# Rows for the experts gathered in two parts of 256 slots

**Trace summary.** How to read it: one execution, slowest core, us unless ns; L and a number is a source line. 1 busy time by engine, 2 the same in 40 slices (tenths; PEclk the granted TensorE clock), 3 DMA queues, 4 the chain that set the end, 5 groups by cost and what they waited for, 6 DMA issues and landing times.

```text
span 2072.5 us, 28682 instructions
## 1 busy us (share of the span) xinstructions
PE 1980.5 (96%) x10495; PEld 1210.9 (58%) x10496; DVE 1218.4 (59%) x2017; ACT 525.4 (25%) x620; POOL 60.8 (3%) x119
## 2 busy tenths in 40 slices
PE   5789999999999999999999999999999999999998
PEld 2468888888888888877887433333333333333332
DVE  2459989998989898988975233332233333333223
ACT  4242434243434434344555100000000000000000
POOL 0000000000000000001000000000000000000000
PEclk9999999999999999999999999999999999999999
DMA  9985585868685858697854999999999799999997
GB/s 356 348 274 166 176 254 183 259 186 240 192 250 175 273 165 265 183 336 253 301 207 203 367 425 426 428 426 426 425 428 426 302 420 426 425 427 427 425 425 323
DMA packets 293261, 654.10 MB, mean 316 GB/s; under 512 B 13580, under 2 KB 188080, under 8 KB 260576
## 3 DMA queue, kind: packets, MB, share of 16 engines
q1 hardware_dynamic: 284240, 626.87, 80.8%
q0 software_dynamic: 8016, 26.40, 3.9%
q10 hardware_dynamic: 960, 0.23, 0.1%
HBM read 642.81 MB, written 10.65 MB: 315 GB/s over the span
## 4 chain that ended last, share of the span: by engine, by line
PE 28%; DMA 24%; DVE 1%; issue 0%; ACT 0%; SPq 0%; DVEq 0%; ACTq 0%
DMA wt<-in_moe_w_down 24%; PE bank L2127 9%; PE bank L2101 7%; PE bank L1919 7%; PE bank L2074 2%; PE bank L2081 1%; PE bank L2044 1%; PE bank L1978 0%; DVE x L1659 0%; DVE x1l L1507 0%; PE bank L2111 0%; PE bank L1859 0%; ACT xgT L948 0%; DVE onehot L1578 0%; DVE x L1431 0%
## 5 line engine op out<-in xcount | busy, mean ns | idle before, releaser
L2101 PE MATMUL bank<-wt,xe 128*64 128x512 f32 x1984 | 448.7, 597 | 34.2 <-DMA wt<-in_moe_w_up 26.2
L1799 PE MATMUL bank<-hTh,whi 128*128 128x256 f32 (+1 forms) x1232 | 394.0, 340 | 0.0
L1800 PE MATMUL bank<-hTl,whi 128*128 128x256 f32 (+1 forms) x1232 | 388.0, 335 | 0.0
L2101 PEld LDWEIGHTS bank<-wt,xe 128*64 128x64 f32 x1984 | 133.1, 136 | 320.7 <-issue 246.2
L1667 DVE SCALAR_TENSOR_TENSOR gsil<-gtanh,bank 128x256 f32<-128x256 f32 x32 | 13.5, 421 | 424.9 <-ACT gtanh L959 424.9
L1799 PEld LDWEIGHTS bank<-hTh,whi 128*128 128x128 f32 x1232 | 233.5, 189 | 26.3 <-issue 2.7
L1800 PEld LDWEIGHTS bank<-hTl,whi 128*128 128x128 f32 x1232 | 233.6, 190 | 23.5
L2127 PE MATMUL bank<-wt,hdn 128*64 128x512 f32 x1024 | 231.8, 598 | 2.1 <-DVE hdn L1672 0.6
L1806 PE MATMUL bank<-hTh,wlo 128*128 128x256 f32 (+1 forms) x1232 | 225.3, 335 | 0.0
L1659 DVE TENSOR_TENSOR x<-x,bank 128x512 f32<-128x512 f32 x256 | 161.5, 684 | 87.5 <-PE bank L2074 87.5
L1806 PEld LDWEIGHTS bank<-hTh,wlo 128*128 128x128 f32 x1232 | 191.8, 190 | 23.7
(11 more groups left out here) (321 smaller groups left out, 2003.6 us busy)
## 6 DMA issues: line engine op xcount, KB each, us to landing
wt<-in_moe_w_gate SPq DMA_DIRECT2D x62, 2048.0 KB, 23.3
wt<-in_moe_w_up SPq DMA_DIRECT2D x62, 2048.0 KB, 24.6
wt<-in_moe_w_down SPq DMA_DIRECT2D x62, 2048.0 KB, 20.7
raw<-in_ssm_w_in SPq DMA_DIRECT2D x77, 1024.0 KB, 5.8
raw<-in_ada_w SPq DMA_DIRECT2D x70, 1024.0 KB, 6.4
raw<-in_ssm_w_out SPq DMA_DIRECT2D x32, 1024.0 KB, 5.8
fr<-in_ada_w SPq DMA_DIRECT2D x18, 1024.0 KB, 12.7
bc<-cum_d POOLq DMA_DIRECT2D x32, 512.0 KB, 5.2
```

The costliest lines, as they stand in the source:

```text
L1799: pe.matmul(bank[:, 0:width], wh[:, k, :], hTh[:, k, 0:width], start=(k == 0), stop=False)
L1800: last = pe.matmul(bank[:, 0:width], wh[:, k, :], hTl[:, k, 0:width], start=False, stop=False)
L2101: last = pe.matmul(GATE_UP[h][SLOTS * c:SLOTS * c + SLOTS, :], rows[:, k, :], wt[j][:, FF * i:FF * i + FF], start=(k < 2), stop=(k >= KC - 2))
```

**Timings so far.**

- time, median of 3 runs: 2075.7 us (2072.02 to 2077.52)
- the profiled execution's own time: 2074.03 us
- its span: 2072.5 us
- PE busy: 1980.5 us (96%)
- DVE busy: 1218.4 us (59%)
- mean transfer rate over the span: 316 GB/s
- chain that ended last: PE, transfers: 28%, 24% (all of it the load of `wt` from the down weights)
- second and third block start in the chain: 1172.47, 1199.63 us
- first piece of that load in the chain: at 1279.67 us, 23.85 us

**Reference program.**

```python
def hier_moe(t, w_group, b_group, w_expert, b_expert, w_gate, w_up, w_down):
    ...
    order = jnp.argsort(expert)           # 512 assignments sorted by expert
    ...
    def expert_block(args):
        tok, e = args
        xb = t_pad[tok]
        hdn = jax.nn.silu(xb @ w_gate[e]) * (xb @ w_up[e])
        return hdn @ w_down[e]
    ys = lax.map(expert_block, (slot_tok.reshape(n_blocks, MOE_BLOCK), block_exp))
    ys = ys.reshape(-1, d) * slot_w.astype(t.dtype)[:, None]
    return jax.ops.segment_sum(ys, slot_tok, num_segments=n + 1)[:n]
```

**Patch.** The gather is made in two parts. Slots 0 to 255 are gathered ahead of the first block, in seven banks that rotate; slots 256 to 511 are gathered behind the first block's down matmuls and first combine, ahead of the loop. The first block's gate and up matmuls wait for the evictions chunk by chunk. The second token tile (`tt == 1`, the one that is gathered first) is stored with each chunk's 128 rows side by side, in columns of the `xgT` buffer that the late part fills; the other tile stays in token order, where a chunk is read with a stride of 16 elements. The load of `down(0)` waits for an earlier signal, the table's matmuls move behind the early gather, one residue piece moves behind the routing, and several tiles have other places.

```diff
@@ -259,31 +259,36 @@
         rs = at("rs", 184, [P, 16, NE])
         ridx = at("ridx", 187, [P, TT, 2, 8], U32)
         onehot = at("onehot", 32, [P, TT, ROWS], F32R)
-        x1h = [at(f"x1h{i}", kb, [P, D], F32R) for i, kb in enumerate((36, 120))]
-        x1l = at("x1l", 16, [P, TT, D], F32R)
+        x1l0 = at("x1l0", 16, [P, D], F32R)
+        x1h0 = at("x1h0", 24, [P, D], F32R)
         tokdiag = at("tokdiag", 36, [P, TT, 4, P])
         tokrow = at("tokrow", 40, [P, 4, L])
 
         xgT = at("xgT", 52, [P, KC, RPAD])
+        xgr = at("xgr", 52, [P, KC, RPAD], F32R)
+        EARLY = 256
+        x1h1, x1l1 = xgr[:, :, 448:576], xgr[:, :, 320:448]
 
         wt = [at(f"wt{j}", kb, [P, 2 * D]) for j, kb in enumerate((88, 104, 152, 168, 120, 0))]
-        osb = at("osb", 16, [P, 2, 512])
-        gate5_h = at("gate5_h", 24, [P, 2, 512])
-        xe = at("xe", 44, [P, KC, SLOTS])
-        gsb = at("gsb", 28, [P, FF])
+        osb = [at(f"osb{c}", kb, [P, 512]) for c, kb in enumerate((50, 194))]
+        gate5_h = at("gate5_h", 44, [P, 2, 512])
+        xe = at("xe", 36, [P, KC, SLOTS])
+        gsb = at("gsb", 48, [P, FF])
         gTb = at("gTb", 184, [P, L])
         wpair = at("wpair", 185, [P, 2, L])
         slot = at("slot", 193.5, [P, P])
         itab = at("itab", 188, [1, 6 * TAB], I32)
-        hdn = at("hdn", 190, [P, FC, SLOTS])
+        hdn = at("hdn", 191, [P, FC, SLOTS])
         blkdiag = at("blkdiag", 191, [P, 2, P])
-        gtanh = at("gtanh", 194, [P, FC, SLOTS])
+        gtanh = at("gtanh", 189.5, [P, FC, SLOTS])
         twin = tri_lo[:, 0:SLOTS]
         gsil = at("gsil", 192, [P, FC, SLOTS])
 
         banks = [ctx.enter_context(nc.psum_tensor(f"bank{i}", [P, 512], F32)) for i in range(8)]
         SUMS = (banks[1], banks[3], banks[6], banks[2])
         GATE_UP = (banks[0], banks[7])
+        EARLY_BANKS = [banks[i] for i in (0, 7, 4, 5, 6, 1, 2, 4, 5, 6, 1, 2, 4, 5, 6, 1)]
+        LATE_BANKS = [banks[i] for i in (0, 7, 4, 5)]
         TURN, CBK, STK = banks[3], banks[4], [banks[5], banks[4]]
         ADAK = banks[2]
         ADAC = banks[2][:, 0:16]
@@ -615,7 +620,7 @@
                     sp.wait_ge(s_logit, TT)
                 up_gate(slice(0, 1), j)
             down(slice(0, 1), 1)
-            sp.wait_ge(s_xg, KC)
+            sp.wait_ge(s_x1, 4 * TT)
             down(slice(0, 1), 0)
             sp.wait_ge(s_mod, 32)
             for h in range(2):
@@ -716,7 +721,7 @@
                       allow_small_or_imprecise_dtypes=True).then_inc(s_iota, 1)
             pool.affine_select(out=strict[:, :], in_=ones[:, :], compare_op=ALU.is_gt, fill=0.0, base=0,
                                pattern=[[1, P]], channel_multiplier=-1).then_inc(s_iota, 1)
-            pool.wait_ge(s_place, TT)
+            pool.wait_ge(s_xg, 2 * KC)
             pool.memset(xgT[:, :, ROWS:RPAD], 0.0).then_inc(s_iota, 1)
 
 
@@ -933,8 +938,9 @@
             act.activation(rms[:, 6:8], ssq[:, 4:6], ACT.Sqrt).then_inc(s_rms, 1)
             act.wait_ge(s_rstd, 3)
             for q in range(4):
-                act.activation(x1h[1][:, 512 * q:512 * q + 512], x1[:, 1, 512 * q:512 * q + 512], ACT.Copy, scale=rstd[:, 7:8]).then_inc(s_x1h, 1)
-            act.activation(x1h[0][:, :], x1[:, 0, :], ACT.Copy, scale=rstd[:, 6:7]).then_inc(s_x1h, 1)
+                act.activation(x1h1[:, :, 32 * q:32 * q + 32], x1[:, 1, 512 * q:512 * q + 512].rearrange("p (c k) -> p k c", k=KC),
+                               ACT.Copy, scale=rstd[:, 7:8]).then_inc(s_x1h, 1)
+            act.activation(x1h0[:, :], x1[:, 0, :], ACT.Copy, scale=rstd[:, 6:7]).then_inc(s_x1h, 1)
             for tt in range(TT):
                 act.wait_ge(s_gmax, tt + 1)
                 act.activation(rt[:, tt, 3, 0:NG], rt[:, tt, 0, 0:NG], ACT.Exp, bias=rt[:, tt, 2, 8:9],
@@ -945,7 +951,7 @@
             act.wait_ge(s_modb, 48)
             for k in range(KC):
                 act.wait_ge(s_xg, k + 1)
-                act.activation(xgT[:, k, 0:ROWS], banks[4 + k % 4][:, :], ACT.Identity, scale=scale_p[:, k:k + 1],
+                act.activation(xgT[:, k, 0:EARLY], EARLY_BANKS[k][:, 0:EARLY], ACT.Identity, scale=scale_p[:, k:k + 1],
                                bias=shift_p[:, k:k + 1]).then_inc(s_xgA, 1)
 
 
@@ -962,7 +968,12 @@
                 act.activation(gsb[:, :], GATE_UP[1][:, :], ACT.Copy).then_inc(s_gc, 1)
                 act.wait_ge(s_gt, 2 * b + 2)
 
+            act.wait_ge(s_diag, 1)
             expert(0)
+            for k in range(KC):
+                act.wait_ge(s_xg, KC + k + 1)
+                act.activation(xgT[:, k, EARLY:ROWS], LATE_BANKS[k % 4][:, 0:ROWS - EARLY], ACT.Identity, scale=scale_p[:, k:k + 1],
+                               bias=shift_p[:, k:k + 1]).then_inc(s_xgA, 1)
             with act.Fori(1, nblk) as b:
                 expert(b)
 
@@ -1503,11 +1514,14 @@
 
                 for q in range(q0, q1):
                     dve.wait_ge(s_x1h, 5 if tt == 0 else q + 1)
-                    cols = slice(512 * q, 512 * q + 512)
-                    dve.scalar_tensor_tensor(x1l[:, tt, cols], x1[:, tt, cols], rstd[:, 6 + tt:7 + tt], x1h[tt][:, cols].bitcast(F32),
-                                             ALU.mult, ALU.subtract).then_inc(s_x1l, 1)
-
-            x1_residue(1, 0, 3)
+                    cols, part = slice(512 * q, 512 * q + 512), slice(32 * q, 32 * q + 32)
+                    if tt == 0:
+                        out, rows, high = x1l0[:, cols], x1[:, 0, cols], x1h0[:, cols]
+                    else:
+                        out, rows, high = x1l1[:, :, part], x1[:, 1, cols].rearrange("p (c k) -> p k c", k=KC), x1h1[:, :, part]
+                    dve.scalar_tensor_tensor(out, rows, rstd[:, 6 + tt:7 + tt], high.bitcast(F32), ALU.mult, ALU.subtract).then_inc(s_x1l, 1)
+
+            x1_residue(1, 0, 2)
             dve.wait_ge(s_logit, TT)
             done()
             for tt in range(TT):
@@ -1555,7 +1569,7 @@
                 dve.tensor_tensor(pick[:, tt, 2, :], pick[:, tt, 0, :], pick[:, tt, 1, :], ALU.add).then_inc(s_pick, 1)
             inc(dve.memset(rs[:, T0, :], 1.0))
 
-            x1_residue(1, 3, 4)
+            x1_residue(1, 2, 4)
             dve.wait_ge(s_rank, 1)
             ch(dve.tensor_copy(rs[:, CNT, :], banks[2][:, 0:NE]))
             ch(dve.tensor_tensor_scan(rs[:, START, :], rs[:, T0, :], rs[:, CNT, :], 0.0, ALU.mult, ALU.add))
@@ -1625,7 +1639,6 @@
                 ch(dve.reciprocal(rt[:, tt, 10, 1:2], rt[:, tt, 10, 0:1]))
                 ch(dve.tensor_tensor(rt[:, tt, 10, 2:3], rt[:, tt, 10, 1:2], r, ALU.mult))
             dve.wait_ge(s_xgA, KC)
-            dve.wait_ge(s_iota, 5)
             dve.wait_ge(s_tab, 1)
             nblk = dve.value_load(itab[0:1, 2 * TAB:2 * TAB + 1], min_val=2, max_val=TAB)
 
@@ -1685,12 +1698,15 @@
                     dve.wait_ge(s_g5, 32)
                 for h in range(2):
                     dve.wait_ge(s_dh[h], b + 1)
-                dve.tensor_tensor(osb[:, 0, :], banks[4][:, :], gate5_h[:, 0, :], ALU.mult).then_inc(s_osb, 1)
+                dve.tensor_tensor(osb[0][:, :], banks[4][:, :], gate5_h[:, 0, :], ALU.mult).then_inc(s_osb, 1)
                 for h in range(2):
                     dve.wait_ge(s_dn[h], b * FC + FC)
-                dve.tensor_tensor(osb[:, 1, :], banks[5][:, :], gate5_h[:, 1, :], ALU.mult).then_inc(s_osb, 1)
+                dve.tensor_tensor(osb[1][:, :], banks[5][:, :], gate5_h[:, 1, :], ALU.mult).then_inc(s_osb, 1)
                 for tt in range(TT):
                     add_rows(b + 1, 0, tt)
+                if first:
+                    dve.wait_ge(s_xgA, 2 * KC)
+                    dve.wait_ge(s_iota, 5)
 
             dve.sem_inc(s_acc2, 12)
             expert(0)
@@ -2038,31 +2054,55 @@
             pe.wait_ge(s_x1l, 4)
             pe.wait_ge(s_x1h, 5)
 
-            def gather(k, half, tt, start=False, stop=False):
-
-                rows = x1h[tt][:, k:D:KC] if half == 0 else x1l[:, tt, k:D:KC]
-                return pe.matmul(banks[4 + k % 4][:, :], rows, onehot[:, tt, :], start=start, stop=stop)
-
-            for k in range(4):
-                gather(k, 0, 1, start=True)
-                gather(k, 1, 1)
-                gather(k, 0, 0)
+            def gather(bank, rows, k, half, tt, start=False, stop=False):
+
+                if tt == 1:
+                    piece = (x1h1, x1l1)[half][:, k, :]
+                else:
+                    piece = (x1h0, x1l0)[half][:, k:D:KC]
+                return pe.matmul(bank[:, 0:rows.stop - rows.start], piece, onehot[:, tt, rows], start=start, stop=stop)
+
+            first_rows, late_rows = slice(0, EARLY), slice(EARLY, ROWS)
+
+            def gather_early(k):
+
+                bank = EARLY_BANKS[k]
+                gather(bank, first_rows, k, 0, 1, start=True)
+                gather(bank, first_rows, k, 1, 1)
+                gather(bank, first_rows, k, 0, 0)
+
+            for k in range(7):
+                gather_early(k)
```

(54 more changed lines are left out.)

**Estimate beforehand.** The stream of expert weights (29.6 us per expert against 27.2 us of TensorE) sets the end; the 6.5 us front gain is given back, about 1 us remains from residue and moved load: 2074.5 us, range 2069.5 to 2080.5.

**After the run.** The kernel needs nearly the same time, 0.25% more.

The changed kernel takes 2078.5 us (median of 20 runs, 2075.29 to 2085.07), the kernel before 2073.77 (median of 20, 2071.66 to 2077.52): ratio 1.0025, 95% interval 1.0019 to 1.0031. It is slower by about 5 us. The three runs known ahead had put the kernel before at 2075.7, 1.9 us too high.

What follows compares the result with a forecast made beforehand.

Steps and rivals of the forecast that it cites:

- The mechanism: Between first and second block: the 6.5 us gained in front is given back, the transfer queue running dry near 1172.
- the sign: Whole kernel: about 1 us remains as gain, 2074.5 us; chances faster 0.18, within 0.3% 0.69, slower 0.13.
- The sizes of the gather: Gather matmuls of 256 columns: 0.12 us for the contiguous tile, 0.22 for the strided one, 10.9 us for 64.
- the second block's speed: Second block starts at about 1179; the third expert's first tile is issued 3.8 us after it, at 1182.6.
- waits and loop entry: Between the first two blocks, beside the late half's 10.9 us of gathering: about 2 us.
- the residue moved away: Ahead of the routing: one residue piece fewer, which with the moved down load leaves about 1 us of gain.

**Why the prediction was right and wrong.**

The prediction said that the gain ahead of the first block would be given back between the first and the second block, because the transfers would run dry there, and it put the change at about 1 us to the good (2074.5 against 2075.7). The kernel became slower by 4.7 us (2078.5 against 2073.8). The mechanism was right and the time lay in the range; the sign was wrong, and the forecast of the change missed by 5.9 us. The time missed by 4.0 alone, because the kernel before was 1.9 us faster than the three runs known ahead had put it.

**Main cause, shown.** Gathering only 256 slots ahead of the first block is worth 7.5 us: with the other 256 left out altogether the kernel took 2065.5 us, beside 2073.0 for the kernel before. Gathering those others behind the first block, the late part, takes 12 to 13 us of that away again (2078.5; 13.0 as it stands, 12.2 if each time is taken against the kernel before of its own series). TensorE's work there delays the second block, the second block's first matmuls release the buffer for the third expert's first load, and from about 1173 to past 1184 us the transfers, which set the end, have nothing to do. Two runs confirm that it is the place. With the late part behind the third block, where the queue has more lead (work issued and not yet moved), the kernel took 2073.35 us, 4.4 to 5.2 less; 1.6 of that is a shorter stop and a milder loss of clock, the rest is the place. In the kernel before, 22.5 us of matmuls whose result nobody reads, put where the changed kernel has its late part, cost 17.8 us: the queue covered 4.7.

**The sizes of the gather: right.** The prediction estimated 10.9 us for 64 gather matmuls of 256 columns; the late part took 11.10. It put the first block 12.0 us behind the gather's start and the second 53; they came at 12.5 and 54.0.

**The step that failed: the second block's speed.** The prediction had the third expert's first load issued 3.8 us behind the second block's start, as in the kernel before. It took 6.5 us. Behind the late part TensorE stood still for 2.6 us (the prediction had counted 2 for waits and loop entry), and then the granted clock was 0.50, 1.2 of 2.4 GHz, until about 1183 us. That clock is 2.7 of the 4.0 us by which the load came later than forecast, counted from the gather's start; the prediction had no term for it. With the loop's bound read early and a shorter wait the stop was 0.26 us, the clock stayed at 1.00, and the time was 2075.07 us, 3.4 less (2.6 against the kernel before of each series): stop and clock together are a fifth to a quarter of the late part's cost and more than half of the net loss, yet without them the kernel is still 0.13% slower than before.

The Trainium skill, "Advanced Engine Details and Errata", section "Sequencer Loop", says that a control instruction is executed in the sequencer's own code, and that other engine instructions can be read and queued meanwhile. The trace fits it: with the bound's read ahead of the 64 matmuls instead of behind them and their wait, the 2.02 us of "issue" time at the loop's entry fell to 0.26. The wait was shortened in the same run, and the share of each was not measured apart.

**The second step that failed: the residue moved away.** The prediction counted a small gain ahead of the gather, about half a microsecond, from one residue piece fewer (it put the gather at 1126 us, against 1126.53 before). Against the traced execution of the kernel before the gather came 1.0 us later instead. The rearranged tile is read with a stride of 16 elements, and ScalarE's pieces took 1160 instead of 712 ns, VectorE's 1084 instead of 744: half of the 1.0 us is lost ahead of the routing (8.80 instead of 8.32 us behind the last projection), half behind it, where two such pieces stand. In two executions in which the clock fell to 0.50 during the routing, though, the unchanged code needed 19.84 us from the last projection to the gather, and the changed kernel 19.93; so the loss is 0.1 to 1.0 us, by execution, and there is no gain in either.

Together with the 4.0 us by which the load was later than forecast, the half microsecond that did not come and the 1.0 lost make 5.5 of the 5.9 us between the forecast of 1.2 us faster and the 4.7 measured; the rest is within what two executions of one kernel differ.

The Trainium skill, "Vector Engine (DVE) Microarchitecture Reference", section 5.2, paragraph "The SBUF access granule: adjacent pairs", says that a port runs at its full rate only on runs of two or more adjacent words, and lists 1.73 against 1.054 ns a column for one source that hops 4 KiB at every element. That is 0.68 ns more for each element; VectorE's pieces of 512 elements here took (1084 - 744) / 512 = 0.66 ns more, so the trace agrees, though the hop here is 16 elements.

**What stays loose.** Putting the late part back ahead of the first block should have saved 4 us by this account. Counted from the gather's start to the end it did (948.4 and 949.2 us in two executions, 952.7 in the changed kernel), but the timed medians, 2078.1 and 2076.0 us in two series, scatter too widely to show it.

**What to carry to other kernels.**

Where a stream of transfers sets the end, look for the engine instruction that releases its next buffer, and ask how much work the queue holds at that moment; work put ahead of that instruction costs its length less this lead. Here the lead was 3.5 to 4.7 us at the second block (a load 16.5 us later cost 13.0, work of 22.5 us cost 17.8) and about 7 two blocks later (a load 14.9 us later cost 7.8). So work that can wait belongs several blocks later. Small pieces, each shorter than the lead, would be the next thing to try; no run did. Read loop bounds ahead of a long run of matmuls, not behind the wait that ends it. None of the variants that gather all 512 slots was faster than the kernel before.

**What the hardware showed unexpectedly.**

A stop of TensorE of 2.6 us inside a kernel that keeps it 96% busy was followed by a granted clock of 0.50, and cost 2.8 us more in the next matmuls (14.94 against 12.17 us for the same 56); a stop of 2.2 us behind the third block was followed by 13.75. Behind the same 64 matmuls a stop of 0.26 us left the clock at 1.00 (12.24 us).

The logits, 40 matmuls of 36 columns, took 4.55 us in one execution and 8.38 in two others, of kernels in which nothing that TensorE does up to there was changed, with 1.00 and 0.50 as the granted clock of their stretch. In those two the gather began 24.7 to 24.8 us behind the last projection instead of 19.9. Without the late part the traced execution with the slow logits took 2069.65 us, three others, of which there is no trace, 2065.2 to 2065.8. The first 1100 us differ as well: in the profiled executions the last projection ended between 1103.6 and 1107.6 us. For a change of 0.25% the traces have to be laid over each other at an instruction, not at zero.

An fp32 matmul of 512 columns left two records here; 26 of them took 22.5 us, 0.87 each. A count in the profile is one of records.
